# Norms over heads with positions on partitions, and one group of sums behind a later projection

## What was changed

The sums are turned: the squared tile is the stationary operand, in four blocks of 128 positions, and a column of ones (or of 1/128) streams, so that the sum of head h, block b lands in one column, with positions on partitions. Root and reciprocal run over [128, 16], [128, 8] or [128, 32]. To spread a head's factors again, four matmuls take one such column, broadcast to [128, 128], as the stationary operand and stream the identity. The norm of attention's keys (`heads`, w_k) keeps its form. The context's four sums move from behind the projection e_dn4 to behind e_dn5.

```diff
     def group_rstd_dve(self, v, use, n):
         v.wait_ge(*self.ev.on("act_drain", use))
-        v.recip(self.rms[0:n, :], self.rms[0:n, :]).then_inc(*self.ev.done("group_rstd", use))
+        v.recip(self.rms[:, 0:n], self.rms[:, 0:n]).then_inc(*self.ev.done("group_rstd", use))
...
-            m = pe.mm(self.banks[0][0:8, :], self.const("subsum")[:, h * 8:(h + 1) * 8], self.sq.tiles[h % 2][:, :], h == 0, h == 7)
+            for b in range(4):
+                m = pe.mm(self.banks[0][:, 8 * b + h:8 * b + h + 1], self.sq.tiles[h % 2][:, b * P:(b + 1) * P], self.const("subsum")[:, 0:1])
...
-            pe.mm(ap, self.pick(8, h), self.rms[0:8, :]).then_inc(*done("psum_full", use))
+            self.spread_pe(pe, ap, [self.rms[:, 8 * b + h:8 * b + h + 1] for b in range(4)]).then_inc(*done("psum_full", use))
...
-        self.group_rstd_act(a, "out_heads", 8, 1)
+        a.wait_ge(*on("psum_full", "out_heads"))
+        a.act(self.rms[:, 0:32], self.banks[0][:, 0:32], ACT.Sqrt, bias=self.eps[:, 1:2]).then_inc(*done("act_drain", "out_heads"))
...
-        pe.mm(self.banks[bank][0:8, 0:n], self.const("dnsum")[:, i * 8:i * 8 + 8], self.sq.tiles[index % 2][:, 0:n], i == 0,
-              i == 3).then_inc(*done("l2_square_used", index))
+        for b in range(n // P):
+            last = pe.mm(self.banks[bank][:, 4 * b + i:4 * b + i + 1], self.sq.tiles[index % 2][:, b * P:(b + 1) * P], self.const("ones")[:, 0:1])
+        last.then_inc(*done("l2_square_used", index))
...
-        pe.mm(ap[:, 0:n], self.pick(4, j), buf[0:4, 0:n]).then_inc(*self.ev.done("psum_full", use))
+        self.spread_pe(pe, ap, [buf[:, 4 * b + j:4 * b + j + 1] for b in range(n // P)]).then_inc(*self.ev.done("psum_full", use))
+
+    def spread_pe(self, pe, ap, cols):
+        for b, c in enumerate(cols):
+            last = pe.mm(ap[:, b * P:(b + 1) * P], c.to_broadcast([P, P]), self.const("ident"))
+        return last
...
         for i in range(4):
             self.project(pe, f"e_dn{4 + i}", self.h)
+            if i == 1:
+                for j in range(4):
+                    self.l2_square_pe(pe, "c", j, LC, 1, j)
             if i > 0:
                 k_square(i - 1)
...
-            if i == 0:
-                pe.wait_ge(*on("dn_consts_in"))
-                for j in range(4):
-                    self.l2_square_pe(pe, "c", j, LC, 1, j)
```

More of the change, by code:

```diff
@@ L1503, in kv_dve @@
             if m == 0:
-                self.group_rstd_dve(v, ("heads", "w_k"), 16)
+                v.wait_ge(*on("act_drain", ("heads", "w_k")))
+                v.recip(self.rms[0:16, :], self.rms[0:16, :]).then_inc(*done("group_rstd", ("heads", "w_k")))
             else:
@@ L1731, in attention_dve @@
                              lambda *_: None)
-        self.group_rstd_dve(v, "out_heads", 8)
+        self.group_rstd_dve(v, "out_heads", 32)
         for h in range(8):
@@ L2349, in l2_square_pe @@
         pe.wait_ge(*on("l2_square", tag, i))
-        pe.mm(self.banks[bank][0:8, 0:n], self.const("dnsum")[:, i * 8:i * 8 + 8], self.sq.tiles[index % 2][:, 0:n], i == 0,
-              i == 3).then_inc(*done("l2_square_used", index))
+        for b in range(n // P):
+            last = pe.mm(self.banks[bank][:, 4 * b + i:4 * b + i + 1], self.sq.tiles[index % 2][:, b * P:(b + 1) * P], self.const("ones")[:, 0:1])
+        last.then_inc(*done("l2_square_used", index))
     def l2_finish_act(self, a, tag, buf, n, bank, index):
         a.wait_ge(*self.ev.on("l2_square_used", index))
-        a.act(buf[0:4, 0:n], self.banks[bank][0:4, 0:n], ACT.Sqrt, bias=self.eps[0:4, 0:1]).then_inc(*self.ev.done("act_drain", ("l2", tag)))
+        c = n // P * 4
+        a.act(buf[:, 0:c], self.banks[bank][:, 0:c], ACT.Sqrt, bias=self.eps[:, 0:1]).then_inc(*self.ev.done("act_drain", ("l2", tag)))
     def l2_finish_dve(self, v, tag, buf, n):
         v.wait_ge(*self.ev.on("act_drain", ("l2", tag)))
-        v.recip(buf[0:4, 0:n], buf[0:4, 0:n]).then_inc(*self.ev.done("l2_root", tag))
+        c = n // P * 4
+        v.recip(buf[:, 0:c], buf[:, 0:c]).then_inc(*self.ev.done("l2_root", tag))
     def l2_scale_pe(self, pe, tag, j, buf, n):
@@ L2401, in dn_in_pe @@
                     c_tokens(j)
-            if i == 0:
-                pe.wait_ge(*on("dn_consts_in"))
-                for j in range(4):
-                    self.l2_square_pe(pe, "c", j, LC, 1, j)
-            elif i > 1:
+            if i > 1:
                 for j in (2 * i - 4, 2 * i - 3):
@@ L2721, in dn_pe @@
             pe.wait_ge(*on("dn_square", h))
-            pe.mm(self.banks[0][0:4, :], self.const("dnmean")[:, 4 * h:4 * h + 4], self.sq.tiles[h % 2][:, :], h == 0,
-                  h == 3).then_inc(*done("dn_square_used", h))
+            for b in range(4):
+                last = pe.mm(self.banks[0][:, 4 * b + h:4 * b + h + 1], self.sq.tiles[h % 2][:, b * P:(b + 1) * P], self.const("dnmean")[:, 0:1])
+            last.then_inc(*done("dn_square_used", h))
         self.project(pe, f"e_z{self.Z_BESIDE}", self.h)
@@ L2728, in dn_pe @@
             pe.wait_ge(*on("group_rstd", "dn_norm"))
-            pe.mm(ap, self.pick(4, h), self.rms[0:4, :]).then_inc(*done("psum_full", use))
+            self.spread_pe(pe, ap, [self.rms[:, 4 * b + h:4 * b + h + 1] for b in range(4)]).then_inc(*done("psum_full", use))
     def dn_dve(self, v):
@@ L2820, in dn_dve @@
         self.behind_barrier(v, "dn_tiles")
-        self.group_rstd_dve(v, "dn_norm", 4)
+        self.group_rstd_dve(v, "dn_norm", 16)
         self.lo_upto(v, f"e_z{self.Z_BESIDE}")
@@ L2888, in dn_act @@
         a.wait_ge(*on("dn_square_used", 3))
-        a.act(self.rms[0:4, :], self.banks[0][0:4, :], ACT.Sqrt, bias=self.eps[0:4, 0:1]).then_inc(*done("act_drain", "dn_norm"))
+        a.act(self.rms[:, 0:16], self.banks[0][:, 0:16], ACT.Sqrt, bias=self.eps[:, 0:1]).then_inc(*done("act_drain", "dn_norm"))
         self.hi_upto(a, f"e_z{self.Z_BESIDE}")
```

## The program it belongs to

```python
def l2norm(t):
    return t * lax.rsqrt(jnp.sum(t * t, axis=-1, keepdims=True) + EPS)

def dn_prepare(qkv, ab, conv_w, a_log, dt_bias):          # delta net, for x (512) and context (256)
    t = jax.nn.silu(dwconv(qkv, conv_w)).astype(jnp.float32)
    q = l2norm(t[..., :DN_QK_W].reshape(b, l, DN_HEADS, DN_DK)) * DN_DK ** -0.5   # 4 heads of 128
    k = l2norm(t[..., DN_QK_W:2 * DN_QK_W].reshape(b, l, DN_HEADS, DN_DK))
...
# diff_attention, after softmax and values: 8 heads of 128
    o = rmsnorm(o, sub_norm, SUBLN_EPS) * (1.0 - lambda_init)
```

## Where the time went without the edit

| what | value |
|---|---|
| time, median of 3 runs | 3276.38 us (3273.44 to 3276.58) |
| profiled execution | 3275.06 us, span 3273.0 us |
| PE / DVE / ACT busy | 3046.4 (93%) / 1856.9 (57%) / 1144.2 (35%) us |
| the chain that ended last | PE 79%, DVE 13%, ACT 5%, issue 2% |
| RECIPROCAL rms<-rms of 4, 8 or 16 partitions x 512 | x5, median 3341 ns |
| granted TensorE clock, 1690 to 1700 us | 1.00 |
| granted TensorE clock, 1704 to 1712 us | 0.50 |
| granted TensorE clock, 2413 to 2423 us | 0.83 |

### One profiled run, no edit

One profiled execution on the slowest core, in us unless ns is written; L12 is line 12 of the kernel. 1 busy time (PEld: TensorE's weight loads), 2 busy tenths in 40 slices (PEclk: granted clock), 3 DMA queues, 4 the chain that ended last, 5 costly groups with the idle time before them and its releaser, 6 DMA issues.

```text
span 3273.0 us, 38601 instructions
## 1 busy us (share of the span) xinstructions
PE 3046.4 (93%) x15826; PEld 2409.7 (74%) x15826; DVE 1856.9 (57%) x2631; ACT 1144.2 (35%) x1736; POOL 255.9 (8%) x241
## 2 busy tenths in 40 slices
PE   7999998999999999999989999988888888988997
PEld 5787776778777668888647888877656788677775
DVE  5645567455555344344665856553555665468774
ACT  4323335333233122223363222243654222333332
POOL 2000100100001000001101000000000344000000
PEclk9999999999999999999999999999998999999998
DMA  3332332223333213232103445423211000233322
GB/s 123 128 106 97 115 99 71 88 98 120 99 123 121 71 65 106 81 105 83 68 1 103 169 172 178 143 91 117 70 49 52 8 15 2 97 120 105 122 97 77
DMA packets 90919, 307.47 MB, mean 94 GB/s; under 512 B 9175, under 2 KB 27095, under 8 KB 88696
## 3 DMA queue, kind: packets, MB, share of 16 engines
q1 hardware_dynamic: 90744, 305.01, 27.9%
HBM read 290.29 MB, written 14.68 MB: 93 GB/s over the span
## 4 chain that ended last, share of the span: by engine, by line
PE 79%; DVE 13%; ACT 5%; issue 2%; DMA 1%; POOL 0%; DVEq 0%; SPq 0%; ACTq 0%
PE bank L324 78%; DVE w_lo L333 2%; PE bank L327 1%; DVE x_tiles L333 1%; DVE hy_U L333 1%; ACT w_hi L330 1%; DVE a_hy_root L347 1%; DVE hy_T L333 1%; DVE hy_x L341 0%; DVE soft_stats L353 0%; DVE a_hy_taps L333 0%; DVE hy_q_lo L333 0%; DVE x_tiles L341 0%; DVE tmp L333 0%; DVE tmp L341 0%
## 5 line engine op out<-in xcount | busy, mean ns | idle before, releaser
L324 PE MATMUL bank<-h_lo,w_hi 128*128 128x512 f32 x2504 | 1026.0, 410 | 91.9 <-DVE w_lo L333 59.9
L324 PE MATMUL bank<-h_hi,w_hi 128*128 128x512 f32 x2504 | 1004.8, 401 | 0.0
L324 PE MATMUL bank<-h_hi,w_lo 128*128 128x512 f32 x2504 | 1003.4, 401 | 0.0
L333 DVE TENSOR_TENSOR w_lo<-w_raw,w_hi 128x1024 fp32r<-128x1024 f32 (+1 forms) x426 | 559.7, 1323 | 247.8 <-ACT w_hi L330 239.7
L324 PEld LDWEIGHTS bank<-h_lo,w_hi 128*128 128x128 f32 x2504 | 479.1, 191 | 255.3 <-issue 81.0
L324 PEld LDWEIGHTS bank<-h_hi,w_lo 128*128 128x128 f32 x2504 | 478.8, 191 | 118.1
L324 PEld LDWEIGHTS bank<-h_hi,w_hi 128*128 128x128 f32 x2504 | 479.8, 192 | 115.6 <-issue 5.0
L330 ACT ACTIVATE w_hi<-w_raw 128x1024 fp32r<-128x1024 f32 (+1 forms) x426 | 458.7, 1093 | 211.9 <-PE bank L324 143.2
L333 DVE TENSOR_TENSOR tmp<-bank,rstd 128x512 f32<-128x512 f32 x96 | 66.2, 690 | 313.3 <-PE bank L324 313.3
L333 POOL TENSOR_TENSOR rms<-rms,square 128x512 f32<-128x512 f32 x61 | 84.9, 1393 | 1701.3 <-ACT square L330 1700.6
L341 DVE SCALAR_TENSOR_TENSOR x_tiles<-bank,x_tiles 128x512 f32<-128x512 f32 x64 | 44.2, 690 | 190.8 <-PE bank L324 190.8
(11 more groups left out here) (404 smaller groups left out, 4127.0 us busy)
## 6 DMA issues: line engine op xcount, KB each, us to landing
w_raw<-in_ffn_gate SPq DMA_DIRECT2D x88, 512.0 KB, 4.1
w_raw<-in_ffn_up SPq DMA_DIRECT2D x88, 512.0 KB, 3.8
w_raw<-in_ffn_down SPq DMA_DIRECT2D x64, 704.0 KB, 4.2
w_raw<-in_dft_f SPq DMA_DIRECT2D x24, 512.0 KB, 3.7
w_raw<-in_e_mod SPq DMA_DIRECT2D x24, 512.0 KB, 3.7
w_raw<-in_o_mod SPq DMA_DIRECT2D x24, 512.0 KB, 3.7
w_raw<-in_e_na SPq DMA_DIRECT2D x20, 512.0 KB, 3.4
w_raw<-in_e_dn SPq DMA_DIRECT2D x20, 512.0 KB, 3.5
```

What stands on the lines that cost most here:

```text
L324: return self.issue(lambda e: e.matmul(out, lhs, rhs, start=start, stop=stop, **kw))
L333: return self.issue(lambda e: e.tensor_tensor(out, a, b, op))
```

## Measured

About level: a run takes 0.39% less time than it did.

| kernel | median us | runs | lowest to highest |
|---|---|---|---|
| before | 3276.38 | 7 | 3273.44 to 3277.92 |
| after | 3263.32 | 7 | 3260.30 to 3266.82 |

The ratio is 0.9961 with a 95% interval of 0.9952 to 0.9971, so 12.8 us less (9.5 to 15.7).

A forecast was written before the change was run, and what follows sets the result against it. TensorE was taken to bound the kernel, waiting for short serial work on ScalarE and VectorE where the change acts. Terms 4.6 + 3.5 + 4.5 - 2.5 = 10.1 us gave 3266 us, range 3259 to 3272 us.

The forecast's parts named there:

- The move: Delta net's input: with the context's sums behind e_dn5, that projection fills TensorE's 5.65 us wait; gain 4.6 us.
- Keys and queries: Delta net's input: narrow reciprocals cut 3.34 us to 0.3 us, gain capped by TensorE's 1.77 us wait each; 3.5 us together.
- Attention's end: After attention's last sums: root and reciprocal shrink by about 3.5 us and the clock may stay up; gain 4.5 us.
- with a short wait the clock may stay up: End of attention: factors took 14.02 us at half clock; a shorter wait may avoid that, within the 4.5 us gain.
- VectorE's pace of some 2 us a head: End of attention: VectorE's own pace limits the rest of the gain there, taken as 4.5 us.
- The output's norm: Delta net's output: the reciprocal is hidden behind e_z4, so gain 0.
- Spreading and sums: Some 20 heads: spreading 1.09 us against 0.99 us, turned sums about as before, part at half clock; charge 2.5 us.
- The forecast way to the other side: Small matmuls at half clock: 20 spreadings and sums cost about 25 us, kernel near 3288 us; chance of slower 0.06.

## Looking back

### Why the prediction was right in its total, and which steps were off

The main cause of the measured 13.1 us (3276.38 to 3263.32) is the delta net's input stage (from the first product of e_ab to VectorE's first memset of the tiles). With the change made there alone (the context's sums moved; the norms of context, keys and queries turned) and the norms of attention's and of the delta net's output left as they were, the kernel took 3263.94 us, and the stage was 121.5 us long instead of 135.4. That the forecast of 10.1 us came within 3 us of the 13.1 is in part luck: the terms below were off in both directions.

- **The move, forecast at 4.6 us: right, within what the profiles tell.** TensorE stood 5.65 us for the context's squares while the next projection's weights were ready. With the sums behind that projection, and nothing else changed, 0.87 us of wait was left and the stage was 5.4 us shorter in one profile and 3.4 us in another.
- **Keys and queries, forecast at 3.5 us together: too small.** This is the step that failed: "TensorE's own wait there is only 1.77 us, so each gives at most that". Two things were wrong with it. The 1.77 us was read behind the keys' reciprocal and taken for the queries' too, where TensorE waited 5.79 us; that fell to 3.13 us, 2.7 us gained. And a wait is no upper bound where the clock falls behind it: from one copy of a projection's result out of its bank to the next, the keys' step took 10.14 us before and 6.54 us after, 3.6 us gained, of which 1.7 us are the projection itself (7.3 us at a mean clock of 0.77, 5.6 us at 1.00). Together 6.3 us. With the reciprocals made as long as before and all else as after, the keys' projection took 7.3 us at a mean clock of 0.77 again, and the input stage grew by 4.7 us.
- **Attention's end, forecast at 4.5 us: 2.4 to 4.6 us by profile** (from the last head's sum to the eighth update of x). The reciprocal shrank from 3.34 to 0.35 us, as forecast. That "with a short wait the clock may stay up" held in one of three profiles with this form and the short reciprocal: there the factors took 7.4 us instead of 14.0 us, and this end 62.2 instead of 66.9 us. In the other two the clock was at half for a part of them, they took 10.1 to 10.2 us, and this end took 64.4 us. In all three TensorE then waited for VectorE's h_lo, up to 1.1 us a head, and the clock fell during those waits or right behind them; with the reciprocal made long again the same waits left it at full. VectorE's pace of some 2 us a head had been named, but no term of the sum came from it. By medians, the kernel with the input's change and this norm took 3260.11 us against 3263.94 us without this norm, 3.8 us less. So whether 4.5 us was too large is open; how much is gained depends on the clock.
- **The output's norm, forecast at 0: it cost 2.2 us** (15.83 to 18.03 us from the first square of the delta net's output to the first load of e_out's weights). That its reciprocal is hidden was right. That the turned sums cost "about as much as before" was wrong there: 4.8 us instead of 3.6 for the four, with the clock at half by their end, and the projection behind them took 7.8 instead of 5.8 us. With the old form put back in this norm alone the sums took 3.6 us and the projection 5.8 us again, behind the same wait of 2.2 us, and the kernel took 3260.11 us, 3.2 us less than with the whole change.
- **Spreading and sums, charged with 2.5 us.** Spreading cost nothing at full clock: 32 passes of 128 columns took 3.5 us, 0.87 us a head, where the forecast had 1.09 us from a nearby row, and one product of 512 columns had cost 0.99 us. What cost time were the turned sums, in two places. One is the output's norm, above. The other is the context's, behind the same wait of 0.9 us with either form: the projection behind them took 8.1 us at a mean clock of 0.67, and 5.7 us at 1.00 with the sums moved but in their old form. There the loss was made good by the end of the next projection, which no longer waited.

The sum by stages is 13.6 + 2.5 - 2.2 = 13.9 us against a forecast of 10.1 us and a measured 13.1 us. The forecast way to the other side, small matmuls at half clock in all 20 heads and in their sums, did not come: these two places are the ones where the profiles show the clock fall with the turned sums and stay up with the old ones, at some 2 us each. Its price had also been added up wrongly: over 1 us for each of 20 spreadings, and as much for the sums, is over 40 us and not 25; and 25 us, less the 8 us of keys, queries and attention, end near 3293 us and not 3288.

What stays open: the move alone and the turned norms alone took 3272.33 and 3272.28 us, 4 us each, while both together save 13 us. In the input stage the two come to 13.1 us or to 11.1 us, by which of two profiles of the move is taken, against 13.6 us together. The move alone once had tiles 5 us longer than before, at a lower clock, in the slowest of its ten executions; in another execution of 3272.11 us, close to its median, it had not, so the long tiles do not explain that median. The profiled execution of the norms alone took 3268.56 us, and where its median loses 3.7 us more was not profiled.

### What to carry to other kernels

Put the few statistics of a norm on as many partitions as there are: the instruction's time went with the columns, 3.34 us for 512 on 4 partitions and 0.25 us for 16 on 128. Do it where root and reciprocal stand ahead of what TensorE waits for; where they are hidden behind a projection, the old form was 3 us better in the one case tried. Before pricing a shorter wait, read the wait at every place where the pattern recurs, and the granted clock of the work behind each.

### What the runs showed of the hardware

- TensorE's clock fell with the turned sums (128 loaded columns and one streamed column a pass) in two places where it stayed up with the old ones. At the delta net's output, TensorE counts as busy for 4.64 of 4.64 us in the turned sums, and the mean granted clock is 0.76; with the same sums as 8 passes of 512 columns, behind the same wait of 2.2 us, it is 1.00. In the three profiles with the new form the projection behind them took 7.2 to 7.8 us, in the five with the old form 5.8 us. Behind the context's moved sums, the projection took 8.1 us at 0.67 with the new form and 5.7 us at 1.00 with the old one; with these sums not moved it took 8.7 us with the new form, behind a wait of 5.56 us, and 5.9 us with the old one, behind 5.65 us. Single heads' turned sums of 8 passes between two projections (0.95 us) left the clock at 1.00. The Trainium skill, TensorE: Matmul & The Clock Gate, "What's actually happening", says that the gate is set by how busy the array has been of late. By the profile's busy time the 4.64 us above do not bear that out: the clock fell in a stretch in which TensorE never paused.
- The projection behind the keys' reciprocal was slow each time that TensorE waited 1.8 us ahead of it: with the wait (the kernel before, both profiles of the move alone, the long reciprocals) it took 7.4 us, without it (the other four profiles) 5.8 to 5.9 us.
- The same code took 260.0 us in one execution of the move alone and 255.1 us in another, at granted clocks of 0.89 and 0.98 in the first 32 us; attention's end with the turned norm took 64.4, 64.4 and 62.2 us. The Trainium skill, TensorE: Matmul & The Clock Gate, "What's actually happening", says that the number of matmuls that run before the clock rises differs from run to run of one kernel; these profiles show that the stretches at half clock differ from run to run here too. A difference of 2 us in one stage, between one profile of each kernel, may therefore be the clock's and not the change's.
- A reciprocal on VectorE took 3.34 to 3.35 us for 512 columns on 4, 8 and 128 partitions alike, 1.74 to 1.75 us for 256 on 4 and on 128, 0.35 us for 32 and 0.25 us for 16.
